# Column order of the short matmuls: from straight walks to blocks in various orders

### Which function is being tuned?

```python
# feed-forward layer
h_lat = h_lat + m_l[:, :, 5] * conv_ffn(n_l, ffn_w_up[i], ffn_conv_w[i], ffn_conv_b[i], ffn_w_down[i])
...
# differential attention
h = rms_norm(x, norm_g)
q, k, v, gate = jnp.split(h @ w_in, 4, axis=-1)
...
o = o.reshape(B, L, D_MODEL) * jax.nn.silu(gate)
return x + o @ w_out
...
# keys and values of the next attention
k, v = jnp.split(rms_norm(x, kv_norm) @ w_kv, 2, axis=-1)
```

### Which lines change?

The columns of the same matmuls are taken in blocks of 8 to 136, and the blocks in various orders: every second block, every fourth, sixteenth or seventeenth, or from the last block to the first with the columns inside a block forwards. The moving operand and the PSUM output of one matmul always have the same order. Each value of the head loop, each output chunk and each part of the feed-forward layer has its own order. The 512-column matmuls keep theirs.

```diff
+def walk(x, run, step=1, back=False):
+
+    if step == 1:
+        x = x.rearrange("p (q c) -> p q c", c=run)
+        return x[:, ::-1, :] if back else x
+    return x.rearrange("p (q s c) -> p s q c", s=step, c=run)
+
+
+QKV_WALK = ((8, 2), (8, 17), (16, 1, True), (8, 1, True))
+GATE_WALK = (68, 2)
+OUT_WALK = ((8, 2), (8, 17), (136, 1, True), (8, 1, True))
+KV_WALK = (8, 2)
+LOW_WALK = ((8, 2), (8, 4), (8, 16))
...
-                            mm = pe.matmul(ps[:, bank + c, n_tok - 1::-1], ws[w], x[:, 2 * r + i, n_tok - 1::-1],
+                            mm = pe.matmul(walk(ps[:, bank + c, 0:n_tok], *order), ws[w], walk(x[:, 2 * r + i, 0:n_tok], *order),
...
-                    return pe.matmul(ps[:, bank + c, 0:T], wlo[:, r % 4, i, c * P:c * P + P], xth[:, 2 * r + i, :],
+                    return pe.matmul(walk(ps[:, bank + c, 0:T], *order), wlo[:, r % 4, i, c * P:c * P + P],
+                                     walk(xth[:, 2 * r + i, :], *order),
...
-                        up_unit(gu + f * 2, r, 0, r == 0, r == 7, resid=8 * p if first and p else None,
+                        up_unit(gu + f * 2, r, 0, r == 0, r == 7, LOW_WALK[p], resid=8 * p if first and p else None,
...
-                        up_unit(gu + f * 2 + 1, r, 4, r == 0, r == 7)
+                        up_unit(gu + f * 2 + 1, r, 4, r == 0, r == 7, LOW_WALK[p])
...
-                    chan_unit(*at(G_A + j * 3, t), xmh, xml, L, 0, t % 8 == 0, t % 8 == 7, chunk, True,
+                    chan_unit(*at(G_A + j * 3, t), xmh, xml, L, 0, t % 8 == 0, t % 8 == 7, QKV_WALK[j], chunk, True,
...
-                    chan_unit(*at(G_GATE, t), xmh, xml, L, 0, t % 8 == 0, t % 8 == 7, 12 + t // 8, True)
+                    chan_unit(*at(G_GATE, t), xmh, xml, L, 0, t % 8 == 0, t % 8 == 7, GATE_WALK, 12 + t // 8, True)
...
-                    chan_unit(*at(G_AOUT, t), oth, otl, L, 0, t % 8 == 0, t % 8 == 7, t // 8 + 16, True)
+                    chan_unit(*at(G_AOUT, t), oth, otl, L, 0, t % 8 == 0, t % 8 == 7, OUT_WALK[t // 8 % 4], t // 8 + 16, True)
...
-                    chan_unit(G_KV, t - 32, xmh, xml, L, 0, t == 32, t == 39, 20)
+                    chan_unit(G_KV, t - 32, xmh, xml, L, 0, t == 32, t == 39, KV_WALK, 20)
```

More of the change, by code:

```diff
@@ L1906, in halves, with chan_unit @@
                         mm.then_inc(sem("pair_done"), 1)
-            def chan_unit(G, r, xh, xl, n_tok, bank, first, last, chunk=None, counted=False, resid=None):
+            def chan_unit(G, r, xh, xl, n_tok, bank, first, last, order, chunk=None, counted=False, resid=None):
                 pe.wait_ge(lo_ready, units_before(G) + (r + 1))
@@ L1924, in chan_unit, with up_unit @@
                 mm.then_inc(unit_used, 1)
-            def up_unit(G, r, bank, first, last, resid=None, tile=None):
+            def up_unit(G, r, bank, first, last, order, resid=None, tile=None):
                 pe.wait_ge(lo_ready, units_before(G) + (r + 1))
@@ L2302, in _ @@
                         pe.wait_ge(sem("g_done"), (t - 32) // 2 + 1)
-                    chan_unit(*at(G_GATE, t), oth, otl, L, 0, t % 8 == 0, t % 8 == 7, 12 + t // 8, True)
+                    chan_unit(*at(G_GATE, t), oth, otl, L, 0, t % 8 == 0, t % 8 == 7, GATE_WALK, 12 + t // 8, True)
             def y_turn(j):
```

### What did one profiled run look like?

The page is one execution under the profiler, slowest core; times in us unless marked ns, Lnnn a source line. Parts: engine busy times, 40 slices in busy tenths (PEclk is TensorE's granted clock), DMA queues, the critical chain, the costliest instruction groups (busy, mean ns, idle before and its releaser), DMA issues.

```text
span 2295.8 us, 34559 instructions
## 1 busy us (share of the span) xinstructions
PE 2261.7 (99%) x13313; PEld 1981.2 (86%) x13313; DVE 1568.4 (68%) x2108; ACT 1134.7 (49%) x1700; POOL 102.7 (4%) x202
## 2 busy tenths in 40 slices
PE   6999999999999999999999999999999999999998
PEld 5888888888888888888888889999999999878987
DVE  6988777777798865667656766666566645655755
ACT  3455444444465543555345554544544445565544
POOL 0010100111100000000000001000000000100000
PEclk9999999999999999999999999999999999999999
DMA  9999788799867756555655655444444444544453
GB/s 385 407 388 380 252 273 268 248 331 328 281 222 276 249 187 201 184 186 180 202 188 188 212 169 179 151 147 147 144 150 141 154 165 153 176 130 127 131 185 127
DMA packets 230041, 493.05 MB, mean 215 GB/s; under 512 B 9682, under 2 KB 12520, under 8 KB 226824
## 3 DMA queue, kind: packets, MB, share of 16 engines
q1 hardware_dynamic: 210384, 432.05, 54.8%
q0 software_dynamic: 14272, 50.99, 6.7%
q10 hardware_dynamic: 5256, 8.20, 1.0%
HBM read 488.49 MB, written 2.10 MB: 214 GB/s over the span
## 4 chain that ended last, share of the span: by engine, by line
PE 93%; DVE 4%; DMA 1%; ACT 1%; issue 1%; SPq 0%; DVEq 0%
PE ps L1873 37%; PE ps L1920 22%; PE ps L1934 14%; PE ps L1939 7%; PE ps L2421 4%; DVE acc L1195 2%; PE ps L2244 1%; DVE wlo L1127 1%; PE ps L2406 1%; PE ps L2263 1%; PE ps L2052 1%; PE ps L2390 1%; DMA raw<-in_a_w_in 1%; PE ps L1901 0%; DMA mods<-in_ada_w 0%
## 5 line engine op out<-in xcount | busy, mean ns | idle before, releaser
L1127 DVE TENSOR_TENSOR wlo<-raw,whi 128x1024 fp32r<-128x1024 f32 x720 | 872.7, 1222 | 500.8 <-ACT whi L582 498.3
L582 ACT ACTIVATE whi<-raw 128x1024 fp32r<-128x1024 f32 x720 | 756.5, 1057 | 805.4 <-PE ps L1873 398.3
L1934 PE MATMUL ps<-xt__59,whi 128*128 128x512 f32 x1408 | 445.9, 396 | 1.2 <-DVE h L1345 0.7
L1873 PE MATMUL ps<-whi,xt__59 128*128 128x512 f32 x1024 | 329.0, 397 | 3.0 <-DVE xt__59 L1264 3.0
L1920 PE MATMUL ps<-xmh__60,whi 128*128 128x272 f32 x1088 | 323.8, 298 | 0.6 <-DVE h L1345 0.3
L1939 PEld LDWEIGHTS ps<-xt__59,wlo 128*128 128x128 f32 x1408 | 264.5, 188 | 59.4
L1920 PE MATMUL ps<-xml__61,whi 128*128 128x272 f32 x1088 | 315.4, 290 | 0.0
L1920 PE MATMUL ps<-xmh__60,wlo 128*128 128x272 f32 x1088 | 314.0, 289 | 0.0
L1939 PE MATMUL ps<-xt__59,wlo 128*128 128x256 f32 x1408 | 281.8, 278 | 0.0
L1873 PEld LDWEIGHTS ps<-whi,xt__59 128*128 128x128 f32 x1024 | 194.2, 190 | 43.8 <-issue 3.7
L1934 PEld LDWEIGHTS ps<-xt__59,whi 128*128 128x128 f32 x1408 | 217.1, 189 | 5.6 <-DVE h L1345 2.2
(11 more groups left out here) (338 smaller groups left out, 3252.5 us busy)
## 6 DMA issues: line engine op xcount, KB each, us to landing
raw<-in_a_w_in SPq DMA_DIRECT2D x128, 1024.0 KB, 5.3
raw<-in_ffn_w_up SPq DMA_DIRECT2D x88, 1024.0 KB, 5.0
ada<-in_ada_w POOLq DMA_DIRECT2D x96, 512.0 KB, 4.5
raw<-in_a_w_out SPq DMA_DIRECT2D x48, 1024.0 KB, 5.8
raw<-in_ffn_w_down SPq DMA_DIRECT2D x44, 1024.0 KB, 5.0
mods<-in_ada_w SPq DMA_DIRECT2D x64, 512.0 KB, 10.2
raw<-in_b_w_in SPq DMA_DIRECT2D x32, 1024.0 KB, 5.3
ada<-in_ada_w SPq DMA_DIRECT2D x16, 1024.0 KB, 8.6
```

What stands on the lines that cost most here:

```text
L582: act.activation(whi[:, r % 4], raw[:, r // 2, r % 2], ACT.Copy).then_inc(hi_ready, 1)
L1127: dve.tensor_tensor(wlo[:, r % 4], raw[:, r // 2, r % 2], whi[:, r % 4].bitcast(F32), ALU.subtract).then_inc(lo_ready, 1)
L1873: mm = pe.matmul(ps[:, bank + tok, :], xs[x], w[:, r % 4, i, :], start=first and i == 0 and n == 0, stop=last and i == 1 and n == 2)
L1934: return pe.matmul(both, whi[:, r % 4, i, c * P:c * P + P], xt_[:, :, k * T:k * T + T], start=first and i == 0, stop=last and i == 1, skip ...
```

### How long did it take before?

| what | value |
|---|---|
| time, median of 3 runs | 2299.17 us (2298.41 to 2299.84) |
| profiled execution, its own time | 2297.75 us |
| its span in the profile | 2295.8 us |
| TensorE matmuls busy | 2261.7 us, 99% of the span |
| TensorE weight loads busy | 1981.2 us, 86% |
| VectorE busy | 1568.4 us, 68% |
| ScalarE busy | 1134.7 us, 49% |
| 272-column matmuls of `chan_unit`, share of the chain that ended last | 22% |
| short matmuls of `up_unit`, share of that chain | 7% |

### What was expected?

The prediction took the kernel to be bound by TensorE where the change acts. It expected the 12 ns besides the columns to stay, a sum of about 0 us, and so 2299 us, range 2289 to 2314.

### Faster or slower?

Change in run time: +0.24%.

The changed kernel took 2304.47 us (median of 10 runs, 2303.24 to 2305.19) against 2298.59 us (10 runs, 2297.40 to 2300.31): slower, ratio 1.0024 with a 95% interval of 1.0016 to 1.0033, some 5.9 us. Its profiled execution has a span of 2301.9 us against 2295.8 us.

A forecast was written before the change was run, and what follows sets the result against it.

The forecast's parts named there:

- TensorE's pace sets the time here: First attention and up projections: idle 0.0 to 0.6 us before matmuls, clock 2.4 GHz, so only matmul pace moves the end.
- A jump between blocks should cost no more than a step back: In 5,440 short matmuls: walking backwards costs nothing per column, so jumps add nothing either; about 0 us.
- The way to the other side: Strongest slower case: some 30 jumps, a cycle each, 12 ns in 1,360 matmuls; 16 us added, 2315 us; slower 0.27.
- The 12 ns besides the columns can shrink with the order: Gain case: column order may shorten the time between matmuls by a nanosecond or two, 5 to 10 us at most; faster 0.25.
- the likeliest case: Whole kernel: the same time as before, 2299 us predicted; chance 0.48.

### Why was the prediction wrong?

**The main cause of the slowdown.** Two of the new walks, blocks of 8 taken in turn from the two halves of the columns (136 or 128 columns apart), slow the reading of the moving operand by 4.8 to 4.9 ns a matmul. 768 attention matmuls and 384 short up matmuls are walked so: 3.7 + 1.9 = 5.5 us, of a measured loss of 5.9 us. With these two walks alone made straight again the kernel took 2299.12 us against 2298.56 us for the one before (ratio 1.0001); with them in every short matmul it took 2324.08 us. With the walk on the reading side alone a group of 192 matmuls lost 0.93 us, on the output side alone 0.02 us.

**TensorE's pace sets the time here: right.** But for one hold-up of 0.5 us no wait came in, and what a group loses the end loses: by starts the last matmul is 6.0 us later.

**"A jump between blocks should cost no more than a step back", and so a sum of 0: the step that failed.** The evidence was that 272 columns walked backwards leave 12 ns besides the columns and 512 walked forwards 14 ns. That shows that a step of one column backwards is free, and two groups walked straight forwards later agreed to -0.02 and +0.14 us. It says nothing of a walk that keeps coming back from a place half the columns away, and 8 of such columns in a run, 32 bytes, do not make it free. The Trainium skill, "SBUF — State Buffer", Specifications, has 16-byte lines that need at least two hits each for full bandwidth, and a penalty for each crossing to a new line; a run of 8 four-byte columns that starts on a line is two whole lines, so by that a far walk, which crosses lines as often as a straight one, would cost no more, and this trace doesn't agree: +4.8 ns.

**The way to the other side, a cycle for each jump and 16 us in all: right in kind, wrong in its law and its size.** A quarter of the matmuls were put at risk, and 1,152 of 5,440 were indeed slowed by some 5 ns. But it isn't one price for each jump: runs of 34, 8 and 4 columns between places 136 columns apart make 7, 33 and 67 jumps and cost 5.5, 4.8 and 5.0 ns, runs of 68 with 3 jumps cost 0.5 ns, and 33 jumps over near blocks (step 2) in the first head quad cost -0.6 ns. A far walk adds some 5 ns, not 12, and to 1,152 matmuls, not 1,360, which is why 16 us came out as 5.5. The sum of this case, 2315 us, also lay 1 us outside the stated range.

**The 12 ns besides the columns can shrink with the order: right, and small.** Blocks of 8 with step 4 gave 1.7 ns back per short up matmul, 0.9 us in the second part; blocks of 8 with step 2 gave 0.6 ns in the first head quad, and cost 1.7 ns in the first part of up. These near walks come to about nothing together: with the far walks undone the ratio was 1.0001, interval 0.9991 to 1.0011.

**The range held the time, the likeliest case did not.** The loss of 0.24% is small but clear of the noise (ratio 1.0016 to 1.0033), where no change was held likeliest. That the time lies in the range is in part luck: the upper end came from a price for each jump, which isn't what was found. The chance of slower, 0.27, was too low because walks that keep going to and fro between two places weren't told apart from walks with as many blocks that move on in small steps.

What stays open: why coming back from a second place costs. Two places read in runs of 8 or 4 cost at each of 18 distances from 136 to 1024 columns; two places closer than 128 columns weren't tried, so it isn't shown that the distance matters. Four places 68 columns apart, with runs of 4, cost -0.4 ns, and four places 64 columns apart, with runs of 8, +5.6 ns. 64 columns are 256 bytes, and at the six distances that are multiples of 256 bytes runs of 4 cost twice what runs of 8 do, so the address may count beside the number of places; no run takes the two apart.

### What carries over to other kernels?

Where matmuls follow each other without a gap, the order in which the moving operand is read is part of their pace, even at an unchanged column count: read it straight or in blocks that move on in small steps (16 and 32 columns cost -1.7 to +1.7 ns here), and don't alternate in short runs between two places of the same row that are 128 columns or more apart. Walks are best priced from starts, matmul by matmul against the same one before, or from means over a window that holds one walk alone: means over all 1,088 matmuls of a line were the same to 1 ns, because only 192 of them had lost 5 ns. Putting a different variant into each weight group of one kernel gave some twenty prices from a single execution, as the untouched groups of the attention agreed within 0.01 us.

### What did the runs show of the hardware?

- Reading the moving operand in turn from two places, at 18 distances from 136 columns up, costs 2.6 to 5.9 ns a matmul of 272 four-byte columns with runs of 8. With runs of 4 it costs 3.8 to 5.0 ns, and 10.6 to 11.8 ns where the distance is a multiple of 256 bytes. At 136 columns, with both sides walked, the number of jumps hardly counts from 7 on: 7, 33 and 67 jumps cost 5.5, 4.8 and 5.0 ns, while 3 jumps cost 0.5 ns.
- The walk of the output in PSUM costs next to nothing for 33 jumps of half the columns: 0.1 and 0.3 ns a matmul in two groups. Shorter runs weren't tried on the output alone.
- Runs of 2 columns (8 bytes) on both sides are dear: 175 ns a matmul between two places and some 240 to 250 ns between four or eight, against 125 ns.
- Runs of 4 columns from 17 places, 16 columns apart, on both sides, were faster than a straight walk: 122.5 ns against 125 ns.
